# One tile's output product split into two column halves, set between the attention steps of a newer tile

### What is the reference?

```python
q, k, v, u, gv = split_proj(x, w_in[l])
att_o = window_attention_prompt(rope(q), rope(k), v, sinks[l])  # softmax over a window, times v
gm_o = gmlp_prompt(u, gv, ...)
mixed = concatenate([rms_norm(att_o), rms_norm(gm_o)], -1)
x = layer_norm(ALPHA * x + einsum('bse,ed->bsd', mixed, w_o[l]), ln1_g[l], ln1_b[l])
y = grouped_moe(x, w_router, router_bias, w_gate[l], w_up[l], w_down[l])   # 16 experts, top 2
x = layer_norm(ALPHA * x + y, ln2_g[l], ln2_b[l])
```

### Which lines change?

`output` takes the column half as an argument. In a turn, TensorE's list was: both halves of the output product of tile t-3, then, for tile t-1, the four turns of probabilities, each laid ahead of the values' product of the one before it. It is now: turns 0 and 1, the left half of the output product, the values' products 0 and 1, turns 2 and 3, the right half, the values' products 2 and 3. On ScalarE all four copies of probabilities now stand ahead of the layer norm's square root; they still stand behind the exponentials of tile t.

```diff
# ScalarE, turn t
                     if t < NT:
                         exponentials(t)
                     if 3 <= t < NT + 1:
-                        probs_out(t - 1, range(2))
+                        probs_out(t - 1, range(4))
 ...
                         act.wait_ge(var1_done, NT * l + t - 2)
                         act.activation(sd[:, t - 3:t - 2], mv[:, t - 3, 1:2], ACT.Sqrt, bias=eps).then_inc(sd1_done, 1)
-                    if 3 <= t < NT + 1:
-                        probs_out(t - 1, range(2, 4))
# TensorE
-                def weighted_values(t):
-                    for j in range(4):
+                def turn_probs(t, js):
+                    for j in js:
                         pe.wait_ge(exp_done, 9 * NT * l + (9 * t + 2 * j + 2))
                         turn(("pt", t, j), l, [probs[:, t % 2, j, a, b * P:(b + 1) * P] for a in range(2) for b in range(2)])
-                        if j:
-                            values(t, j - 1)
-                    values(t, 3)
 ...
-                def output(t):
-                    wait_read(pe, ("mt", t, 1), l)
-                    for c in range(2):
-                        if t == 0:
-                            wait_unit(pe, l, 9 + 2 * c)
-                        wait_free(pe, ("wo", c, t), l)
-                        product(("wo", c, t), 0, [(2 * c % RB, 0), ((2 * c + 1) % RB, 4)], HALF,
-                                last=True if t == NT - 1 else None, a_hi=mt_hi, a_lo=mt_lo)
+                def output(t, c):
+                    if c == 0:
+                        wait_read(pe, ("mt", t, 1), l)
+                    if t == 0:
+                        wait_unit(pe, l, 9 + 2 * c)
+                    wait_free(pe, ("wo", c, t), l)
+                    product(("wo", c, t), 0, [(2 * c % RB, 0), ((2 * c + 1) % RB, 4)], HALF,
+                            last=True if t == NT - 1 else None, a_hi=mt_hi, a_lo=mt_lo)
 ...
+                    if 1 <= t < NT + 1:
+                        turn_probs(t - 1, (0, 1))
                     if t >= 3:
-                        output(t - 3)
+                        output(t - 3, 0)
                     if 4 <= t < NT + 2:
                         turn_logits(t - 4)
                     if 1 <= t < NT + 1:
-                        weighted_values(t - 1)
+                        values(t - 1, 0)
+                        values(t - 1, 1)
+                        turn_probs(t - 1, (2, 3))
+                    if t >= 3:
+                        output(t - 3, 1)
+                    if 1 <= t < NT + 1:
+                        values(t - 1, 2)
+                        values(t - 1, 3)
                     if 2 <= t < NT + 2:
                         turn_mixed(t - 2)
                     if 3 <= t < NT + 1:
                         turn_x1(t - 3)
```

### Where does the old version spend its time?

One profiled execution on the slowest core, in us unless ns is written; L12 is line 12 of the kernel. 1 busy time (PEld: TensorE's weight loads), 2 busy tenths in 40 slices (PEclk: granted clock), 3 DMA queues, 4 the chain that ended last, 5 costly groups with the idle time before them and its releaser, 6 DMA issues.

```text
span 1274.6 us, 16577 instructions
## 1 busy us (share of the span) xinstructions
PE 1068.9 (84%) x5422; PEld 883.5 (69%) x5422; DVE 901.6 (71%) x1084; ACT 695.7 (55%) x847; POOL 211.1 (17%) x156
## 2 busy tenths in 40 slices
PE   4999799947999999998289988997489999999920
PEld 3887688736777777777269867885478787777820
DVE  2573864568788888886768557635769798888838
ACT  2413573254777777775323257523467777777720
POOL 3000000007212222210310000000451111121103
PEclk9999889977999999999589987999589999999975
DMA  9423100026999999998814202002299999999851
GB/s 295 139 74 99 67 34 25 22 94 195 358 365 354 372 346 374 376 349 297 287 50 140 87 13 83 34 25 85 79 327 354 351 366 373 365 377 366 324 193 58
DMA packets 115621, 273.24 MB, mean 214 GB/s; under 512 B 10017, under 2 KB 13057, under 8 KB 114401
## 3 DMA queue, kind: packets, MB, share of 16 engines
q1 hardware_dynamic: 98608, 227.36, 50.2%
q0 software_dynamic: 14336, 33.00, 7.3%
q10 hardware_dynamic: 2608, 12.06, 2.6%
HBM read 262.00 MB, written 25.22 MB: 225 GB/s over the span
## 4 chain that ended last, share of the span: by engine, by line
PE 45%; DMA 18%; DVE 14%; issue 11%; ACT 6%; DVEq 2%; POOL 2%; POOLq 1%; ACTq 1%; SPq 0%
DMA raw<-in_w_gate 13%; PE bankA L1466 9%; PE bankB L1466 8%; DVE w_lo L384 5%; PE bankC L1466 4%; ACT w_hi L378 4%; PE bankA L1678 4%; PE bankD L1466 3%; PE bankB L1678 3%; PE bankG L1531 3%; DVE xt_lo L399 2%; PE bankE L1455 2%; PE bankC L1701 2%; PE bankD L1701 2%; DMA raw<-in_w_up 2%
## 5 line engine op out<-in xcount | busy, mean ns | idle before, releaser
L384 DVE TENSOR_TENSOR w_lo<-raw,w_hi 128x2048 fp32r<-128x2048 f32 x216 | 487.5, 2268 | 113.7 <-ACT w_hi L378 112.4
L378 ACT ACTIVATE w_hi<-raw 128x2048 fp32r<-128x2048 f32 x216 | 409.8, 1902 | 220.3 <-DMA raw<-in_w_down 53.6
L1678 PE MATMUL bankA<-w_hi,xt_hi 128*128 128x512 f32 x256 | 104.1, 407 | 21.1 <-DVE xt_lo L399 21.0
L1678 PE MATMUL bankB<-w_hi,xt_hi 128*128 128x512 f32 x256 | 102.8, 401 | 0.0
L1678 PE MATMUL bankA<-w_lo,xt_hi 128*128 128x512 f32 x256 | 101.3, 396 | 0.0
L1678 PE MATMUL bankA<-w_hi,xt_lo 128*128 128x512 f32 x256 | 101.3, 396 | 0.0
L1678 PE MATMUL bankB<-w_hi,xt_lo 128*128 128x512 f32 x256 | 100.2, 391 | 0.0
L1678 PE MATMUL bankB<-w_lo,xt_hi 128*128 128x512 f32 x256 | 99.7, 390 | 0.0
L593 POOL DMA_INDIRECT y_rows<-expert_out,idx x32 | 53.4, 1669 | 218.0 <-ACT expert_out L847 218.0
L587 POOL DMA_INDIRECT rows<-x_rows,idx x24 | 43.6, 1815 | 249.2 <-PE bankF L1455 223.6
L1678 PEld LDWEIGHTS bankA<-w_hi,xt_hi 128*128 128x128 f32 x256 | 49.0, 192 | 40.1 <-issue 30.5
(11 more groups left out here) (315 smaller groups left out, 2479.6 us busy)
## 6 DMA issues: line engine op xcount, KB each, us to landing
raw<-in_w_gate SPq DMA_DIRECT2D x64, 1024.0 KB, 8.2
raw<-in_w_up SPq DMA_DIRECT2D x64, 1024.0 KB, 7.8
raw<-in_w_down SPq DMA_DIRECT2D x64, 1024.0 KB, 7.3
raw<-in_w_in SPq DMA_DIRECT2D x12, 1024.0 KB, 8.6
raw<-in_w_o SPq DMA_DIRECT2D x8, 1024.0 KB, 5.4
y_rows<-y_rows ACTq DMA_DIRECT2D x8, 1024.0 KB, 8.3
x_rows<-x POOLq DMA_DIRECT2D x10, 512.0 KB, 2.9
raw<-in_w_in SPq DMA_DIRECT2D x4, 512.0 KB, 8.3
```

The lines of the kernel that those rows point to most:

```text
L378: act.activation(w_hi[:, s % RB, :, 0:n], raw[:, s % RB, :, 0:n], ACT.Copy).then_inc(hi_done, 1)
L384: dve.tensor_tensor(w_lo[:, s % RB, :, 0:n], raw[:, s % RB, :, 0:n], w_hi[:, s % RB, :, 0:n].bitcast(F32), ALU.subtract).then_inc(lo_done, 1)
L1678: ins = pe.matmul(out, a[:, 4 * k + t, (c % 2) * P:(c % 2 + 1) * P], w[:, (s + k) % RB, t, :], start=(k == t == 0 and a is xt_hi and w is ...
```

### What were the times without the change?

| what | value |
|---|---|
| profiled execution, time / span | 1276.52 us / 1274.6 us |
| PE busy over the span | 1068.9 us (84%) |
| DVE / ACT busy over the span | 901.6 us (71%) / 695.7 us (55%) |
| share of PE in the chain that ended last | 45% |
| PE busy from 168 to 187 us (turn t = 3, first layer) | 18.75 of 19.00 us |
| PE's waits for a copy of probabilities, 168 to 262 us | 0.7 us in 3 waits |
| PE's longest wait for such a copy (ended at 154.68 us, t = 1) | 4.03 us |

### Did it help?

The edit cost 2.7% of the run time.

The changed kernel takes 1308.58 us (median of four runs, 1304.23 to 1310.28) beside 1272.93 us for the kernel before in the same rounds: a ratio of 1.0274, 95% interval 1.0241 to 1.0307. It is slower, by 35.7 us.

What follows compares the result with a forecast made beforehand. TensorE, busy 18.75 of 19.00 us in turn 3, sets the end. Waits of 2.9 + 1.5 + 3 x 2.5 less 1.5 give 10.4 us a layer, 21 for two; with 4 for the clock, 1299 us (1284 to 1322).

Steps and rivals of the forecast that it cites:

- The wait for the copies: TensorE before the values' products 0 and 1: waits for ScalarE's copies, 2.9 us in turn 3, about 1 to 1.7 in turn 4.
- The wait for the layer norm: TensorE behind the right half: 5.2 us on VectorE less 2.7 of other work, 2.5 us in each of turns 3, 4, 5.
- The saving: TensorE's order in the turns: interleaving fills little idle time, under 1 us a turn; about 1.5 us saved a layer.
- The clock: TensorE behind the new waits: waits of 2.5 to 2.9 us may lower its granted clock; 4 us put on that.
- The rival: In the turns: new waits overlap existing ones, early sums and copies slide turns together; about 1272 us; within 1% given 0.16.

### Why was the prediction right, and where its sizes were off?

It said slower, about 1299 us, from two new waits of TensorE and a small allowance for the clock; 1308.58 us was measured, inside its range of 1284 to 1322. The two waits came as described, but turn 4's share of the first was far too large, and the clock's term was far too small.

The main cause is the place of the right half of the output product: it stands behind the values' products 0 and 1 (probabilities times values). With this half put back directly behind the left one (and ScalarE's list as before), and everything else of TensorE's new order kept, the kernel took 1275.36 us, against 1308.58 us with the change and 1274.7 us for the kernel before beside it. Three costs follow from that place, against one saving.

- *The wait for the copies.* Step: the left half alone, 5.46 us, no longer covers ScalarE's exponentials, which stand ahead of its copies of the transposed probabilities, so TensorE waits for a copy 2.9 us in turn 3 of the loop and about 1 to 1.7 us in turn 4. Turn 3 was right: 2.54 us in the trace. Turn 4 was not: 0.15 us. There the first copy began at 206.01 us, 6.3 us after TensorE began the transposes 0 and 1 (199.76), and those transposes, the left half and a transpose of the router's logits took TensorE about as long; a forecast from two numbers that differ by under a microsecond could not carry its 1 to 1.7.
- *The wait for the layer norm.* Step: VectorE takes 5.2 us for the layer norm from the end of the right half, TensorE has only 2.7 us of other work behind it, so it waits 2.5 us in turns 3, 4 and 5. It waited 2.66 us in each. ScalarE's share in the change, the copies 2 and 3 ahead of the square root, is not what delays it: ScalarE had been idle for 7.02 us when the variance came. When two of the copies were put ahead of the exponentials and their wait was gone, these three waits stayed at 2.7 us each.
- *The saving.* Step: 1.5 us a layer for the short waits between transposes and products. The trace of the kernel before has 0.7 us of them in the turns 3 to 5, and with the change turn 3, counted from the loop's start, begins 0.5 us earlier (the transposes of the queries just ahead of it at 43.0 instead of 43.5 us): 1.2 us. This term stood.
- *The clock.* Step: "I put 4 us on that", for both layers. This is the term that was mis-sized. Behind each of the four waits of 2.5 to 2.7 us in a layer TensorE ran for some microseconds at the lower of its two levels: the granted clock was 0.57 from 176 to 184 us and 0.58 from 220 to 228, 1.00 in both before. In the loops the same 755 matmul records kept TensorE busy for 132.2 and 133.8 us, where they took 124.4 us before in either layer, at a mean granted clock of 0.88 and 0.87 instead of 0.93: 7.8 and 9.4 us more, 17.2 us together. Filling the waits with 160 useless transposes made the loops 8.0 and 6.7 us shorter and the median 9.6 us lower (1299.02 us). So the low clock costs some 15 to 17 us of the loops, not 4.

The sum by the trace: 10.7 us of waits a layer (2.54 + 0.15 + 3 x 2.66), less 1.2 us saved, is 9.5 us where 10.4 were forecast. Over the whole loop TensorE stood still 10.8 and 9.9 us longer than before; in the first layer the rest is a longer wait for VectorE's part of the queries early in the loop (3.6 us, 2.4 before), which no term of the prediction has. That both layers' 20.7 us come so close to the forecast 21 is in part luck: turn 4's wait was forecast 1.4 us too large, the three for the layer norm 0.5 us too small together, and the early wait is missing. With the 7.8 and 9.4 us by the clock these are the 18.6 and 19.3 us by which the loops grew. With 17 us for the clock instead of 4 the prediction's sum would have been 1312 us. The rival, that the waits overlap and nothing is lost, fell: they stand behind each other in the turn, one for ScalarE and one for VectorE.

Over stretches of several microseconds the granted clock moves between 0.50 and 1.00, with means in between where a stretch holds both levels. The Trainium skill ("TensorE: Matmul & The Clock Gate", Part 1) names two states of this clock, 1.2 and 2.4 GHz, and idleness as what leads back to the lower; the trace agrees, with 0.50 behind the 4.03 us wait of turn 1 and 0.57 on average from the 2.54 us wait on.

What stays open: with two copies put ahead of the exponentials alone, the loops were 7.2 and 8.1 us shorter than in the changed kernel, but the device time of 1303.69 us is not told apart from 1308.58 us by the intervals (1.0262, 1.0212 to 1.0312, against 1.0274, 1.0241 to 1.0307, of the kernel before). The stretches of expert work behind the loops differ by 5.5 us each between the two profiled executions, and no run here says why. Nor does the length of a wait alone say whether the clock falls: with the copies first, one wait of 2.66 us in the second layer left it at 1.00 (818 to 842 us), and with the waits filled, it fell to 0.66 from 834 to 838 us behind a wait of 0.82 us.

### What carries over to other kernels?

In an engine that is busy 18.75 of 19 us there is no idle time to fill, but there is cover to lose: a long block of work on the busy engine hides what the others do meanwhile, and splitting it breaks that cover on both sides, for what must be ready after its first part and for what starts only at its end. Before moving a block later, count from its end the chain that hangs on it (here 5.2 us of layer norm) and the work that is left on the engine until the result is wanted (2.7 us). And price a new wait on TensorE at more than its length: here 10.7 us of waits a layer brought 7.8 and 9.4 us of slower matmuls with them.

### What was not expected of the hardware?

In the changed kernel waits of 2.5 to 2.7 us brought the granted clock down, four times in a layer, and adding 160 transposes of a constant in their place lowered the median by 9.6 us. The transposes kept the clock up at the layer norms: 2.3 us of them and a rest of 0.48 us stood where 2.66 us of wait had been, and the stretch behind held 1.00 (216 to 228 us) where the changed kernel had 0.58 (220 to 228 us). At the copies of turn 3 in the first layer, where 1.12 us of wait were left behind them, the mean was 0.79 (176 to 184 us). The Trainium skill ("TensorE: Matmul & The Clock Gate", Part 4: PE-mode transpose) says that the full clock does not set in for transposes. Here, behind matmuls at the full clock and with only 0.48 us of wait left, it stayed at 1.00 through 20 of them, so for holding it the measurement decides.
